# p times ple_proj computed one tile a turn in the experts' last 16 turns, its result kept for the tail

**Profiler page.** One profiled execution on the slowest core, in us unless ns is written; L12 is line 12 of the kernel. 1 busy time (PEld: TensorE's weight loads), 2 busy tenths in 40 slices (PEclk: granted clock), 3 DMA queues, 4 the chain that ended last, 5 costly groups with the idle time before them and its releaser, 6 DMA issues. The chain is left out here.

```text
span 2589.1 us, 39798 instructions
## 1 busy us (share of the span) xinstructions
PE 2390.8 (92%) x15752; PEld 1419.5 (55%) x15753; DVE 922.8 (36%) x1961; ACT 737.5 (28%) x1231; POOL 404.8 (16%) x501
## 2 busy tenths in 40 slices
PE   6989998999999999879959999999999999998997
PEld 5867776766776667657743333333333333334786
DVE  3234443444445443445442111112111111114576
ACT  4137775232232232255420000000000000003664
POOL 2022222634445434200000000000000000001000
PEclk9999999999999999779979999999999999998999
DMA  6322231211111110075559999999999999996555
GB/s 221 129 60 71 67 79 47 67 44 43 44 45 45 44 45 18 3 247 189 170 212 380 422 422 421 421 421 422 421 422 421 421 421 421 422 422 231 183 183 183
DMA packets 212905, 579.25 MB, mean 224 GB/s; under 512 B 31312, under 2 KB 120144, under 8 KB 160080
## 3 DMA queue, kind: packets, MB, share of 16 engines
q1 hardware_dynamic: 205936, 544.49, 55.1%
q0 software_dynamic: 1728, 16.25, 1.8%
q10 hardware_dynamic: 5120, 16.78, 1.6%
HBM read 546.56 MB, written 30.93 MB: 223 GB/s over the span
## 5 line engine op out<-in xcount | busy, mean ns | idle before, releaser
L2163 PE MATMUL moe_ps<-moe_w_up,moe_x_T 128*64 128x512 f32 x2048 | 450.5, 593 | 40.2 <-DMA moe_w_up<-in_w_up 39.4
L2163 PEld LDWEIGHTS moe_ps<-moe_w_up,moe_x_T 128*64 128x64 f32 x2048 | 144.7, 137 | 339.6 <-issue 270.0
L2136 PE MATMUL moe_ps<-x_rows,take 128*64 128x512 f32 x1056 | 241.1, 599 | 14.7 <-PEq L45 14.7
L2184 PE MATMUL moe_ps<-moe_w_down,moe_hid_T 128*64 128x512 f32 x1024 | 232.2, 595 | 0.0
L1061 PE MATMUL mix_ps<-norm_high,mix_w_high 128*128 128x512 f32 x384 | 179.9, 468 | 11.2 <-POOL mix_w_low L1567 9.8
L2268 DVE TENSOR_TENSOR moe_hid<-moe_sig,moe_ps 128x256 f32<-128x256 f32 x32 | 13.5, 421 | 470.8 <-ACT moe_sig L2208 470.8
L2370 POOL DMA_INDIRECT tail_y<-expert_rows,slot x8 | 10.2, 1274 | 1058.0 <-POOLq L45 1024.4
L2136 PEld LDWEIGHTS moe_ps<-x_rows,take 128*64 128x64 f32 x1056 | 73.7, 138 | 153.1 <-issue 153.1
L1061 PE MATMUL mix_ps<-norm_high,mix_w_low 128*128 128x512 f32 x384 | 152.4, 397 | 0.0
L1061 PE MATMUL mix_ps<-norm_low,mix_w_high 128*128 128x512 f32 x384 | 152.2, 396 | 0.0
L2208 ACT ACTIVATE moe_sig<-moe_ps 128x256 f32<-128x256 f32 x32 | 12.3, 384 | 465.3 <-PE moe_ps L2163 465.3
(11 more groups left out here) (390 smaller groups left out, 4269.1 us busy)
## 6 DMA issues: line engine op xcount, KB each, us to landing
moe_w_up<-in_w_up SPq DMA_DIRECT2D x128, 2048.0 KB, 24.7
moe_w_down<-in_w_down SPq DMA_DIRECT2D x64, 2048.0 KB, 21.4
out_weights<-in_w_out SPq DMA_DIRECT2D x64, 512.0 KB, 3.9
tail_weights<-in_ple_gate SPq DMA_DIRECT2D x64, 512.0 KB, 4.3
mix_w_rkv<-in_w_in SPq DMA_DIRECT2D x52, 512.0 KB, 3.8
attn_w_qk<-in_w_in SPq DMA_DIRECT2D x16, 1024.0 KB, 5.5
expert_rows<-moe_y ACTq DMA_DIRECT2D x64, 256.0 KB, 6.8
values_weights<-in_w_in SPq DMA_DIRECT2D x8, 1024.0 KB, 15.8
```

The lines of the kernel that those rows point to most:

```text
L2136: ins = pe.matmul(ps[64 * c:64 * c + 64, 6 + b, :], take[:, t, :], x_rows[:, t, (2 * c + b) * BANK:(2 * c + b + 1) * BANK], start=(t == 0) ...
L2163: ins = pe.matmul(ps[64 * c:64 * c + 64, 2, :].rearrange("p (a f) -> p a f", a=2), x_T[:, k, :], cols[:, :, c, :], start=(k == 0), stop=(k ...
L2184: ins = pe.matmul(ps[64 * c:64 * c + 64, 4 + b, :], hid_T[:, f % 2, f // 2, :], w_d[:, n, s, (2 * c + b) * BANK:(2 * c + b + 1) * BANK], s ...
```

**Old kernel.**

- time, median of 3 runs: 2587.08 us (2586.63 to 2588.45)
- the profiled execution: its own time, its span: 2590.87 us, 2589.1 us
- granted TensorE clock over the span, mean: 0.974
- busy: TensorE, VectorE, ScalarE: 2390.8, 922.8, 737.5 us
- experts: DMA rate in the 40-slice strip: 421 to 422 GB/s
- first and last start of a matmul with p or ple_proj: 2353.2 and 2444.1 us

**Reference program.**

```python
hn = rms_norm(x, ln2_g[i])
x = x + hier_moe(hn.reshape(B * S, D), router_g[i], router_g_b[i], router_e[i], router_e_b[i],
                 w_up[i], w_down[i]).reshape(B, S, D)
gate = jax.nn.sigmoid(rms_norm(x) @ ple_gate[i])
x = x + rms_norm((p[i] @ ple_proj[i]) * gate, ple_norm_g[i])
```

**Modification.** Sixteen turns of the experts (16 to 31) each compute one tile of p @ ple_proj into PSUM bank 0, after the w_up matmuls and before the gather; ScalarE copies it to `emb`, which now lives from the experts to the end of the tail. p is transposed in turn 15. ple_proj comes in four column blocks with two buffers, two of them at the start of the stage and two in between turns. Turns 15 to 31 are no longer in the hardware loop but written out. All of it goes from the tail.

```diff
@@ -2067,11 +2067,14 @@
             self.load_down(sp, 0, n)
 
 
-def experts(nc, C, gain, W, E, D, F2, R, x_rows, y_dram, ahead):
+def experts(nc, C, gain, W, E, D, F2, R, x_rows, y_dram, loads, emb):
 
 
     F = F2 // 2
     KT, FT, ITEMS = D // P, F // P, R["max_items"]
+    CB = D // BANK
+    TILES = x_rows.shape[1] * CB
+    FIRST = E - TILES
     UP, DOWN, w_u, w_d, up_in, down_in = W.UP, W.DOWN, W.w_u, W.w_d, W.up_in, W.down_in
     with Stage(nc, "moe") as st:
         g = st.sb("gain", [P, KT])
@@ -2089,13 +2092,16 @@
                                       "item_steps", "item_ready", "item_turned",
                                       "x_scaled", "up_used", "up_done",
                                       "sigmoid", "gated", "hidden", "hid_turned", "hid_kept", "down_used",
-                                      "y_kept_v", "y_kept_s", "stored")}
+                                      "y_kept_v", "y_kept_s", "stored", "p_turned", "p_kept", "embedded",
+                                      "embed_kept")}
         block = st.block()
 
         def turns(eng, turn):
 
             turn(0, 0, 0, True)
-            with eng.Fori(1, E) as i:
+            with eng.Fori(1, FIRST - 1) as i:
+                turn(i, i, i * SLOTS, False)
+            for i in range(FIRST - 1, E):
                 turn(i, i, i * SLOTS, False)
             eng.wait_ge(sem["items_ready"], 1)
             n_items = eng.value_load(R["n_items"][0:1, 0:1], min_val=0, max_val=ITEMS)
@@ -2112,11 +2118,14 @@
             with nc.allow_non_contiguous_dma("a gain per partition"):
                 sp.dma_start(g[:].rearrange("p (n s) -> p n s", s=2), gain.rearrange("(n p s) -> p n s", p=P, s=2)
                              ).then_inc(sem["gain_in"], 16)
-            ahead(sp)
+            loads.ahead(sp)
 
             def turn(i, expert, row, first):
                 if first:
                     return
+                if isinstance(i, int) and i > FIRST and (i - FIRST) % NT == 0 and (i - FIRST) // NT + 1 < CB:
+                    sp.wait_ge(sem["embedded"], i - FIRST)
+                    loads.load(sp, (i - FIRST) // NT + 1)
                 for n in range(UP):
                     sp.wait_ge(sem["up_used"], (i - 1) * UP + n + 1)
                     W.load_up(sp, expert, n)
@@ -2138,8 +2147,33 @@
                                         stop=(t == NT - 1))
                 ins.then_inc(sem["gathered"], 1)
 
+            def turn_p():
+
+                pe.wait_ge(loads.rows_in, 16)
+                for k in range(loads.KP):
+                    for t in range(NT):
+                        ins = pe.transpose(ps[:, k, t * P:(t + 1) * P], loads.rows[:, t, k * P:(k + 1) * P],
+                                           C["ident"][:])
+                    ins.then_inc(sem["p_turned"], 1)
+
+            def embed(i):
+
+                c, t = divmod(i, NT)
+                if t == 0:
+                    pe.wait_ge(loads.weights_in[c % 2], 16 * (c // 2 + 1))
+                if i == 0:
+                    pe.wait_ge(sem["p_kept"], loads.KP)
+                for k in range(loads.KP):
+                    ins = pe.matmul(ps[:, 0, :], loads.p_T[:, k, t * P:(t + 1) * P], loads.weights[:, c % 2, k, :],
+                                    start=(k == 0), stop=(k == loads.KP - 1))
+                ins.then_inc(sem["embedded"], 1)
+
             def turn_x(i):
 
+                if isinstance(i, int) and i == FIRST:
+                    pe.wait_ge(sem["p_kept"], loads.KP)
+                if isinstance(i, int) and i > FIRST:
+                    pe.wait_ge(sem["embed_kept"], i - FIRST)
                 for b in range(2):
                     wait_apart(pe, sem["x_in"], i * 2 + b + 1)
                     block_rows = x_in[:, b * BANK:(b + 1) * BANK].rearrange("q (a p s) -> q a s p", a=2, s=2)
@@ -2165,6 +2199,10 @@
                             if c == 0 and k == KT - 1:
                                 ins.then_inc(sem["up_done"], 1)
                     ins.then_inc(sem["up_used"], 1)
+                if isinstance(i, int) and i == FIRST - 1:
+                    turn_p()
+                if isinstance(i, int) and i >= FIRST:
+                    embed(i - FIRST)
                 gather(i + 1, 0)
                 pe.wait_ge(sem["hidden"], i + 1)
                 for c in range(2):
@@ -2206,6 +2244,15 @@
                     keep_gathered(0)
                 act.wait_ge(sem["up_used"], (i + 1) * UP)
                 act.activation(sig[:], ps[:, 2, 0:F // 2], ACT.Sigmoid).then_inc(sem["sigmoid"], 1)
+                if isinstance(i, int) and i == FIRST - 1:
+                    for k in range(loads.KP):
+                        act.wait_ge(sem["p_turned"], k + 1)
+                        act.activation(loads.p_T[:, k, :], ps[:, k, :], ACT.Copy).then_inc(sem["p_kept"], 1)
+                if isinstance(i, int) and i >= FIRST:
+                    c, t = divmod(i - FIRST, NT)
+                    act.wait_ge(sem["embedded"], i - FIRST + 1)
+                    act.activation(emb[:, t, c * BANK:(c + 1) * BANK], ps[:, 0, :], ACT.Copy
+                                   ).then_inc(sem["embed_kept"], 1)
                 keep_gathered(i + 1)
                 act.wait_ge(sem["down_used"], (i + 1) * DOWN)
                 if not first:
@@ -2287,31 +2334,36 @@
 class EmbeddingLoads:
 
 
-    def __init__(self, nc, keep, p, ple_proj):
+    def __init__(self, nc, keep, p, ple_proj, emb):
+        NT = p.shape[0] // P
         self.p, self.proj, self.KP = p, ple_proj, p.shape[1] // P
-        self.rows = keep.enter_context(nc.sbuf_tensor("embed_p_rows", [P, p.shape[0] // P, p.shape[1]], F32,
-                                                       side="right"))
-        self.weights = keep.enter_context(nc.sbuf_tensor("embed_weights", [P, self.KP, ple_proj.shape[1]], F32,
-                                                          side="right"))
-        self.rows_in, self.weights_in = nc.alloc_semaphore("embed_rows_in"), nc.alloc_semaphore("embed_weights_in")
+        self.rows = emb[:, NT - 1, 0:NT * p.shape[1]].rearrange("p (t n) -> p t n", n=p.shape[1])
+        self.weights = keep.enter_context(nc.sbuf_tensor("embed_weights", [P, 2, self.KP, BANK], F32, side="right"))
+        self.p_T = keep.enter_context(nc.sbuf_tensor("embed_p_T", [P, self.KP, p.shape[0]], F32, side="right"))
+        self.rows_in = nc.alloc_semaphore("embed_rows_in")
+        self.weights_in = [nc.alloc_semaphore(f"embed_weights_in{n}") for n in range(2)]
+
+    def load(self, sp, c):
+        sp.dma_start(self.weights[:, c % 2, :, :],
+                     self.proj.rearrange("(k p) n -> p k n", p=P)[:, :, c * BANK:(c + 1) * BANK]
+                     ).then_inc(self.weights_in[c % 2], 16)
 
     def ahead(self, sp):
-        sp.dma_start(self.rows[:], self.p.rearrange("(t q) n -> q t n", q=P)).then_inc(self.rows_in, 16)
-        sp.dma_start(self.weights[:], self.proj.rearrange("(k p) n -> p k n", p=P)).then_inc(self.weights_in, 16)
-
-
-def layer_tail(nc, C, R, y_dram, x_rows, loads, ple_gate, ple_norm_g, out):
+        sp.dma_start(self.rows, self.p.rearrange("(t q) n -> q t n", q=P)).then_inc(self.rows_in, 16)
+        for c in range(2):
+            self.load(sp, c)
+
+
+def layer_tail(nc, C, R, y_dram, x_rows, emb, ple_gate, ple_norm_g, out):
 
 
     NT, D = x_rows.shape[1], x_rows.shape[2]
-    KT, KP, CB = D // P, loads.KP, D // BANK
+    KT, CB = D // P, D // BANK
     SLOT, RING, DEEP, Y, SIGS = 2, 4, 4, 3, 2
     JOBS = 2 * CB
     STEPS = JOBS * KT
     with Stage(nc, "tail") as st:
-        emb = st.sb("emb", [P, NT, D])
         y = st.sb("y", [P, Y, D])
-        p_T = st.sb("p_T", [P, KP, NT * P])
         x_h, x_l = st.sb("x_high", [P, KT, 2 * P], F32R), st.sb("x_low", [P, KT, 2 * P], F32R)
         ring = st.sb("weights", [P, RING, SLOT, BANK])
         w_h, w_l = st.sb("w_high", [P, DEEP, BANK], F32R), st.sb("w_low", [P, DEEP, BANK], F32R)
@@ -2323,10 +2375,10 @@
         ps = st.psum()
         y_in = [st.sem(f"y_in{n}") for n in range(Y)]
         landed = [st.sem(f"landed{n}") for n in range(RING)]
-        (added, pieces, p_turned, p_kept, ple, ple_kept, turned, x_high, x_low, high, low, multiplied, product, gate,
+        (added, pieces, turned, x_high, x_low, high, low, multiplied, product, gate,
          gated, rows_squared, gate_squared, vsteps, inverse, rooted, final_inverse, final_rooted, scaled, gained, done,
          gain_in, stored) = (st.sem(n) for n in (
-             "added", "pieces", "p_turned", "p_kept", "ple", "ple_kept", "turned", "x_high", "x_low", "high", "low",
+             "added", "pieces", "turned", "x_high", "x_low", "high", "low",
              "multiplied", "product", "gate", "gated", "rows_squared", "gate_squared", "vector_steps", "inverse",
              "rooted", "final_inverse", "final_rooted", "scaled", "gained", "done", "gain_in", "stored"))
         block = st.block()
@@ -2373,16 +2425,6 @@
 
         @block.tensor
         def _(pe):
```

(44 more changed lines are left out.)

**Outcome.** The edit hardly moved the run time (-0.17%).

The changed kernel takes 2584.73 us (median of 15 runs, 2579.89 to 2588.32), the kernel before, run beside it, 2588.55 us (15 runs, 2584.18 to 2594.17). The ratio is 0.9983, 95% interval 0.9976 to 0.9990: faster by 0.17%, some 4 us. The forecast was 9.6 us and a time of 2577.5 us, so the direction was right and 60% of the gain is missing.

A forecast was written before the change was run, and what follows sets the result against it. The prediction took the DMA engines to bound the experts and TensorE the tail's steps; -13.8 - 1.5 + 1.5 + 2.2 + 2.0 = -9.6 us gave 2577.5 us, range 2571 to 2586.

The forecast's parts named there:

- What leaves the tail's steps: Tail: the eight tiles between the steps, 1.72 us of TensorE each, are all on the path; -13.8 us.
- The tile against the slack of a turn: Experts' turns 16 to 30: a tile costs 2.2 us, just the slack; 0.1 us each taken as uncovered, +1.5 us.
- The loads move the same bytes: Loads of the changed kernel: they move the same bytes, with no term in the sum.
- The last turn: Experts' turn 31: the last weights are already there, so all 2.2 us of the tile are exposed; +2.2 us.
- The tail's start: Tail's start: VectorE's first cut of x comes earlier, -1.5 us; TensorE's first steps at the lower clock, +2.0 us.
- The strongest rival: Experts' turns: tiles delay every buffer reload, nothing is hidden; 35 us in against 15 out, about 2607 us; slower had 0.09.

**Why the prediction was wrong.**

The kernel became about 4 us faster, and not 9.6. The main cause: the tail lost 14.1 us of work on the bounding engine, but the experts' last 16 turns took back 9.3 us (6.9 from turn 16 to 31 and 2.4 after it), where 3.7 had been allowed. With 0.8 us more in the experts' first half, no more than further traces of the same code scatter there, and 0.5 at the tail's start the two traces differ by 3.5 us. The unforeseen part has two main sources: each tile exceeded the slack of its turn by 0.25 us (3.8 us in 15 turns, where 1.5 were allowed), and two blocks of ple_proj, 1.0 MB in all, were loaded inside DMA-bound turns, with SyncE holding back the reloads behind them, and not in a gap at the start (2.4 us in the two turns that have them; nothing was allowed). Some 0.7 us more lie in small delays of three other turns.

**What leaves the tail's steps: right.** Eight tiles between the steps at 1.72 us each were to give 13.8 us. From the tail's first to its last sigmoid the time went from 167.38 to 153.27 us, -14.1 us.

**The tile against the slack of a turn: right mechanism, wrong size.** The prediction took 2.2 us of slack and 2.2 us of cost, equal, and allowed 0.1 us uncovered a turn, 1.5 us in sum. TensorE's turn became 31.35 us instead of 31.10, 0.25 us in each of 15 turns, 3.8 us. Both sizes were too large, and the slack by more. The wait row said 2.48 us idle against 0.3 in stream, but after a wait two pairs of weight loads go off at once (the row shows x4, one in stream x2), which gives one pair's 0.43 us back: the slack was about 1.8 us. The kernel before says the same in another way: its turns 2 to 6, in which TensorE never waits, took 29.29 us, 1.81 less than the later ones. The tile cost 1.98 us in the last turn, from the sigmoid to the copy of the turn's result (15.61 before, 17.59 after), and 31.35 - 29.29 = 2.06 us in the turns. The difference of two such numbers is small, and it is paid once a turn. With the tile cut to half its width the ordinary turns returned to 31.10 us, which shows that it was the tile.

**"The loads move the same bytes": the step that failed.** The prediction put the loads at nothing. They move the same bytes, but not at the same price. Before the first reload of an expert's weights is asked for, the DMA engines had stood still for some slices already in the kernel before; all of ple_proj fitted in there. The change took 1.0 MB out of this gap and put it into two turns in which the DMA engines are full, and these took 32.45 and 32.64 us where their neighbours took 31.35. With all blocks loaded at the start, the 15 turns from 16 to 31 were 3.06 us shorter and nothing else longer; that kernel took 0.9971 of the time of before (0.9961 to 0.9981) against 0.9983 (0.9976 to 0.9990) of the changed one. This shows what the loads in the turns cost, but not by which way. One way is the bytes: 0.52 MB at 421 GB/s are 1.24 us a block. The other is the order: SyncE waits for a tile before it issues the block, which held back the four w_up reloads behind it, the first by some 12.6 us, and the DMA engines moved 410 GB/s in these two turns and not 421, by estimate 0.8 us of transfers lost in each. Together that is more than the 1.1 and 1.3 us measured, so part was hidden, and no run separates the two.

**Written-out turns: not in the sum at all.** In the kernel before, writing out turns 15 to 31 and nothing else made it slower, ratio 1.0013 (1.0004 to 1.0022), with three turns 0.6, 1.0 and 1.4 us over 31.10. In the changed kernel this is mostly not added to the tile's 3.8 us but hidden under it: with the blocks loaded early and full tiles the 15 turns took 470.38 us, which is 15 times 31.35 plus 0.1. The likely reason, not tested, is that TensorE needs 31.35 us a turn and the DMA engines 31.10, so a late load has 0.25 us a turn in reserve. The cost came into sight when the tile was halved: the ordinary turns were at 31.10, and four turns were 6.0 us over that in sum, 2.5 of it the bytes of the blocks. So shrinking the tile alone won only 0.93 us in these turns; two causes share one place on the path. What in the straight-line code delays a load is open: nearly every such turn fetches instructions by DMA, and only one in six is long. The Trainium skill, in "Runtime: NRT & Kernel Launch", section "Instruction fetch mechanics", says that instructions come in 16 KiB blocks and that crossing a block's end is mostly hidden. The size agrees (0.02 MB a packet). On DMA-bound turns the straight-line code was not free here, about 3 us in 15 turns; whether the crossings themselves are what cost, no run shows.

**The last turn: right.** In turn 31 nothing waits for a load behind the tile, so 2.2 us were to be exposed; from its sigmoid to the tail's first gather it was 2.4 us more.

**The tail's start: the sum right by luck, one term too small.** The prediction had 1.5 us off, because VectorE's first cut of x no longer waits behind the tiles, and 2.0 us on for a lower clock, +0.5; the two traces show +0.5 (52.85 to 53.38 us from first gather to first sigmoid). The 1.5 us came: the cut starts 0.04 us after the last long add and not 1.48. But from the cut to the first sigmoid the time went from 33.32 to 36.27 us, +3.0 and not +2.0, and the sum fits only because the gathers and adds were 1.0 us shorter in this trace (17.07 us, 18.05 before), which is within the scatter: over all traces they took 16.8 to 18.5. Two other executions of the unchanged tail, with only turns written out ahead of it, had 50.08 and 50.54 us from gather to sigmoid, and three with the changed tail (in kernels that differ from the changed one only in the experts) 52.26, 53.33 and 54.59. From the cut to the sigmoid the three unchanged tails took 30.8 to 33.3 us and the four changed ones 34.9 to 36.3. The granted clock was 0.50 throughout the transposes and first steps of the changed kernel, where TensorE had been idle for 18 us ahead of them. Sixteen idle-time matmuls put there did not make the kernel faster (ratio 0.9986, 0.9976 to 0.9996), and the clock was at 0.50 again in the first steps. How much of this stretch is the clock was not settled.

**The strongest rival**, that the turns hide nothing and the time is 2607 us, did not come: of 16 tiles of 2 us each, 32 us, the turns hid all but 3.8 and the last one's 2.4. Its mechanism, reloads delayed by the tile, did show where SyncE waits for a tile itself, in two turns of 16.

**What to carry to other kernels.**

Work moved into the slack of a stage that repeats is priced by the difference of two nearly equal numbers: take the slack from what a turn would be without the wait, including what the pipeline gives back after it, and multiply a shortfall by the turns. A load's price depends on where it is issued: here 1.0 MB were free in a gap of the DMA engines and cost about 3 us in a DMA-bound loop, so moving a load needs the strip of DMA use at both places. A wait put ahead of a load also holds back every load behind it on the same engine, so look at what stands behind it. And a loop written out to give single turns other work should be timed by itself, as it may cost as much as the work it carries.

**What the runs showed of the hardware.**

- Straight-line code instead of a hardware loop lengthened some DMA-bound turns by 0.6 to 1.4 us, 3 us over 15 turns, while turns of 29.3 us with the same written-out code, in which TensorE was busy all the time, kept their length. The DMA engines as a whole moved 421 GB/s in a long turn as in its neighbours.
- A passage between 64-column pairs and full-width matmuls left TensorE's weight loads idle for 0.81 us on the way in and 0.76 on the way out, against 0.28 in stream. The Trainium skill, in "TensorEngine Tiling (Array Packing)", section "Key Properties", says that changing the tiling mode drains the engine. The trace agrees, with 0.5 us more idle a passage than in stream; as pairs go off together behind it, the whole tile cost 1.98 to 2.06 us against 1.72 in the tail, some 0.3 us for both passages.
- One wait of SyncE, for a tile of TensorE, held back four reloads, the first by some 12.6 us, in a DMA-bound turn, and the DMA rate of that turn was 410 GB/s and not 421.
